# Turning the second half of the mixing blocks' merged tile by DMA, too

**Profile.** One profiled execution on the slowest core, in us unless ns is written; L12 is line 12 of the kernel. 1 busy time (PEld: TensorE's weight loads), 2 busy tenths in 40 slices (PEclk: granted clock), 3 DMA queues, 4 the chain that ended last, 5 costly groups with the idle time before them and its releaser, 6 DMA issues.

```text
span 1526.4 us, 18891 instructions
## 1 busy us (share of the span) xinstructions
PE 1518.8 (100%) x7139; PEld 1246.7 (82%) x7139; DVE 993.9 (65%) x1219; ACT 814.4 (53%) x1074; POOL 376.5 (25%) x410
## 2 busy tenths in 40 slices
PE   9999999999999999999999999999999999999999
PEld 7888888788888888888878888887888888788887
DVE  6566566665555656466766656568966666897664
ACT  6454455565444644357765454366375445637542
POOL 1443020014420344011101342023641011365001
PEclk9999999999999999999999999999999999999999
DMA  9684763267567674665536765664664466475454
GB/s 312 211 256 168 263 210 133 90 215 244 171 203 243 200 229 149 202 234 179 179 125 206 222 210 172 227 227 153 208 192 166 166 214 248 143 229 159 166 177 140
DMA packets 265944, 299.18 MB, mean 196 GB/s; under 512 B 84709, under 2 KB 179349, under 8 KB 265872
## 3 DMA queue, kind: packets, MB, share of 16 engines
q1 hardware_dynamic: 263248, 290.16, 57.9%
q0 software_dynamic: 2480, 8.03, 1.5%
q10 hardware_dynamic: 144, 0.03, 0.0%
HBM read 278.24 MB, written 1.07 MB: 183 GB/s over the span
## 4 chain that ended last, share of the span: by engine, by line
PE 90%; DVE 5%; ACT 3%; issue 1%; POOL 1%; DMA 0%; POOLq 0%; DVEq 0%; ACTq 0%
PE ACC L959 25%; PE ACC L966 25%; PE ACC L960 25%; PE ACC L887 1%; PE ACC L1160 1%; PE ACC L1162 1%; PE ACC L1161 1%; DVE WL L2628 1%; PE TB L984 1%; DVE YC L2640 1%; PE ZB L1124 1%; PE ACC L1257 1%; PE ACC L1259 1%; PE ACC L1258 1%; PE ACC L1050 1%
## 5 line engine op out<-in xcount | busy, mean ns | idle before, releaser
L2323 DVE TENSOR_TENSOR WL<-RAW,WH 128x2048 fp32r<-128x2048 f32 (+2 forms) x256 | 518.7, 2065 | 202.9 <-ACT WH L1552 201.8
L1552 ACT ACTIVATE WH<-RAW 128x2048 fp32r<-128x2048 f32 (+3 forms) x254 | 419.5, 1698 | 156.9 <-PE ACC L966 97.0
L959 PE MATMUL ACC<-WH,XH 128*128 128x512 f32 (+2 forms) x1272 | 491.1, 387 | 0.3 <-DVE XL L2352 0.2
L960 PE MATMUL ACC<-WH,XL 128*128 128x512 f32 (+2 forms) x1272 | 488.1, 385 | 0.0
L966 PE MATMUL ACC<-WL,XH 128*128 128x512 f32 (+2 forms) x1272 | 334.2, 384 | 0.0
L959 PEld LDWEIGHTS ACC<-WH,XH 128*128 128x128 f32 x1272 | 238.9, 188 | 52.0 <-issue 3.0
L960 PEld LDWEIGHTS ACC<-WH,XL 128*128 128x128 f32 x1272 | 238.9, 188 | 46.3
L966 PEld LDWEIGHTS ACC<-WL,XH 128*128 128x128 f32 x1272 | 236.2, 188 | 47.4
L1656 ACT ACTIVATE SIDE<-ACC,RX 128x256 f32<-128x256 f32 x88 | 41.3, 473 | 214.7 <-PE ACC L966 214.7
L2160 POOL COPY HID<-TURNED 128x512 uint16<-128x512 uint16 x88 | 113.6, 1335 | 162.6 <-DMA TURNED<-PLANES 162.6
L959 PE MATMUL ACC<-WH,HH 128*128 128x512 f32 x352 | 137.3, 390 | 0.0
(11 more groups left out here) (339 smaller groups left out, 1942.3 us busy)
## 6 DMA issues: line engine op xcount, KB each, us to landing
RAW<-w_in_in SPq DMA_DIRECT2D x66, 1024.0 KB, 6.8
RAW<-ffn_w_gate_in SPq DMA_DIRECT2D x42, 1024.0 KB, 5.1
RAW<-ffn_w_up_in SPq DMA_DIRECT2D x42, 1024.0 KB, 7.5
RAW<-ffn_w_down_in SPq DMA_DIRECT2D x32, 512.0 KB, 4.4
RAW<-ffn_w_down_in SPq DMA_DIRECT2D x16, 1024.0 KB, 6.6
RAW<-mlstm_w_in_in SPq DMA_DIRECT2D x16, 1024.0 KB, 6.9
RAW<-ffn_w_down_in SPq DMA_DIRECT2D x16, 768.0 KB, 5.7
RAW<-attn_w_in_in SPq DMA_DIRECT2D x12, 1024.0 KB, 7.1
```

The source lines that it names most:

```text
L959: nc.tensor.matmul(bank, lh, wh[:, i, :], start=first and i == 0, stop=False)
L960: nc.tensor.matmul(bank, ll, wh[:, i, :], start=False, stop=False)
L1552: nc.scalar.activation(WH[:, slot, lo:hi], RAW[:, slot, lo:hi], ACT.Copy).then_inc(hi_ready, 1)
L2323: nc.vector.tensor_tensor(WL[:, slot, lo:hi], RAW[:, slot, lo:hi], WH[:, slot, lo:hi].bitcast(F32), ALU.subtract).then_inc(lo_ready, 1)
```

**Starting point.**

- time before, median of 3 runs: 1527.6 us (1527.33 to 1528.03)
- the profiled execution's own time: 1528.3 us
- its span in the profile: 1526.4 us
- TensorE busy (PE): 1518.8 us, 100%
- VectorE busy (DVE): 993.9 us, 65%
- ScalarE busy (ACT): 814.4 us, 53%
- GpSimd busy (POOL): 376.5 us, 25%
- chain that ended last, by engine: PE 90%, DVE 5%, ACT 3%

**Computes.**

```python
h = rms_norm(x, norm_g[l])
p = h @ w_in[l]                       # 1024 -> 8776 columns: inputs and gates of three branches
y_a = short_conv_mixer(...)           # 512 -> 1024
y_b = sparse_attention_mixer(...)     # 512 -> 1024
y_c = pool_mixer(...)                 # 512 -> 1024
g = jax.nn.sigmoid(mgate.reshape(B, S, 3, D))
merged = g[:, :, 0] * y_a + g[:, :, 1] * y_b + g[:, :, 2] * y_c
x = x + merged @ w_o[l]
```

**Change tried.** The turns by DMA get an eighth name, `merged_end`, which shares the buffers of `merged`. After the last branch chunk GpSimd makes planes of XN's columns 512 to 1023, SyncE issues their DMA transposes after the loads of both out chunks, and GpSimd puts them together in YT once VectorE has read the first half out of it. ScalarE and VectorE split the second half from YT rather than from PSUM. The TensorE transposes go, and the hook that the out product calls for its second half is a wait for `merged_lo`.

```diff
-        MIX_TURNS = ("q", "k", "conv_in", "conv_gate", "pool_gate", "attn_gate", "merged")
+        MIX_TURNS = ("q", "k", "conv_in", "conv_gate", "pool_gate", "attn_gate", "merged", "merged_end")
+        MIX_PLANES["merged_end"] = MIX_PLANES["merged"]
+        MIX_TURNED["merged_end"] = MIX_TURNED["merged"]
...
@@ SyncE, mix2, after the loop over ORDER
+                turn("merged_end")
...
@@ TensorE, mix2
-                def merged(half):
-
-                    for g in (2 * half, 2 * half + 1):
-                        group(at.group % 2, at.group, lambda tok, kk: XN[:, tok, (2 * g + kk) * P:(2 * g + kk + 1) * P],
-                              (blocks_used, at.block + 1))
-                        at.group += 1
...
-                at.rounded += KD // 4
-                pe.wait_ge(merged_lo, 2 * (layer + 1))
-                out_product(lambda: merged(1))
+                pe.wait_ge(merged_lo, 4 * layer + 2)
+                out_product(lambda: pe.wait_ge(merged_lo, 4 * layer + 4))
...
@@ ScalarE, mix2
-                def merged():
-                    act.wait_ge(weights_used, at.chunk + 1)
+                def merged(half):
+                    if half == 0:
+                        act.wait_ge(weights_used, at.chunk + 1)
                     for g in range(2):
-                        act.wait_ge(hidden_merged, mix_turn(layer, "merged", g))
-                        nc.scalar.activation(XH[:, 2 * g:2 * g + 2, :], YT[:, 2 * g:2 * g + 2, :], ACT.Copy).then_inc(merged_hi, 1)
+                        act.wait_ge(hidden_merged, mix_turn(layer, "merged_end" if half else "merged", g))
+                        nc.scalar.activation(XH[:, 4 * half + 2 * g:4 * half + 2 * g + 2, :], YT[:, 2 * g:2 * g + 2, :],
+                                             ACT.Copy).then_inc(merged_hi, 1)
...
                     if kind == "out":
-                        activations((2, 3))
+                        merged(1)
                         out_tail()
...
@@ GpSimd, mix2
+                    elif name == "merged_end":
+                        pool.wait_ge(merged_lo, 4 * layer + 2)
...
                 turn("merged", mid[0])
+                pool.wait_ge(blocks_used, at.block + 25)
+                turn("merged_end", mid[1])
...
@@ VectorE, mix2
-                def merged():
+                def merged(half):
                     for g in range(2):
-                        dve.wait_ge(merged_hi, 2 * layer + g + 1)
-                        part = slice(2 * g, 2 * g + 2)
-                        nc.vector.tensor_tensor(XL[:, part, :], YT[:, part, :], XH[:, part, :].bitcast(F32), ALU.subtract).then_inc(merged_lo, 1)
+                        dve.wait_ge(merged_hi, 4 * layer + 2 * half + g + 1)
+                        part = slice(4 * half + 2 * g, 4 * half + 2 * g + 2)
+                        nc.vector.tensor_tensor(XL[:, part, :], YT[:, 2 * g:2 * g + 2, :], XH[:, part, :].bitcast(F32),
+                                                ALU.subtract).then_inc(merged_lo, 1)
...
                     if kind == "out":
-                        activations((2, 3))
+                        merged(1)
                         out_tail()
```

More of the change, by code:

```diff
@@ L324, in program @@
         YA = KT2[:, 1]
-        MIX_MERGED = dict(q=QM, k=KT2[:, 0], conv_in=CM, conv_gate=CM, pool_gate=YT, attn_gate=AGT, merged=YT)
+        MIX_MERGED = dict(q=QM, k=KT2[:, 0], conv_in=CM, conv_gate=CM, pool_gate=YT, attn_gate=AGT, merged=YT, merged_end=YT)
         def small(name, shape):
@@ L2026, in mix2 @@
                         split_next(SIZES[b + 1], (0,))
-                        merged()
+                        merged(0)
                         split_next(SIZES[b + 1], (1,))
```

**Forecast.** The prediction took TensorE as the bound (busy 1518.8 of 1526.4 us). Two blocks starting 8.7 us later add 17.4 us to 1527.6, smaller terms roughly cancelling: 1545 us, range 1540 to 1550.

**Effect.** Slower: a run takes 1.9% more time than it did.

The kernel became slower: 1556.47 us (1556.01 to 1556.99) against 1527.69 us of the kernel before beside it, a ratio of 1.0188 with a 95% interval of 1.0176 to 1.0201. That it is slower is beyond the noise; whether by more than 2% isn't settled by this interval. The direction was as forecast, but the loss is 28.8 us where 17.4 us had been forecast, and the time lies outside the range.

A forecast was written before the change was run, and what follows sets the result against it.

The forecast's parts named there:

- Where TensorE waits: Out product, at the second-half hook where the transposes stood (1240.33 us), with two first-half quarter products behind it; nothing wins time back.
- The length of the turn: Second half's turn by GpSimd and DMA: 11.1 us as for the first half, from 1238.6 to about 1249.8 us.
- slow matmuls behind the wait: Matmuls after TensorE's idle stretch may run slowly for a while: about 1 us a block.
- small savings: Short waits for WL in the out product vanish, about 1 us in all; with a slightly quicker turn, roughly cancel slow matmuls.
- the second turn's DMA would be quicker: Second half's turn in each mixing block: slightly quicker because no weight load runs beside it; no separate size given.
- the later start: Next matmul after the out product's hook moves from 1241.12 to 1249.8 us: 8.7 us later a block, 17.4 us for two.
- one way to a faster kernel: Second turn, under 2 us, gets through before TensorE reaches the hook; only transposes and waits go: 1525 us; faster 0.03.

**Why the prediction was right in direction and wrong in size.**

**The main cause.** The turn of the merged tile's second half (GpSimd copies into planes, DMA transposes, GpSimd copies back, roundings by ScalarE and VectorE) ends 14.06 us after its data are there, and TensorE stands still for it: 12.27 us in the first mixing block and 12.60 us in the second. That, and a lower clock behind each wait, replaced 0.8 us of transposes a block. When the wait was moved behind two more quarters of the out product and three VectorE splits of weights beside the turn were left out, the time fell from 1556.5 to 1529.7 us, against 1528.1 us for the kernel before.

**Where TensorE waits.** The prediction said that the wait stands in the out product after two of the four quarters that need only the tile's first half, and that nothing behind it wins the time back. That held: with the wait two quarters later alone the kernel took 1544.2 us, 12.3 us less, and the next matmul began at the same time as before that edit (1252.6 against 1252.8 us).

**The length of the turn.** The prediction took it from the first half's turn, 11.1 us from GpSimd's start to the last piece of XL, the remainder that the rounding leaves. This is the term that was mis-sized: it measured 14.0 us. The copies into planes took 8.4 us in place of 4.2 us; what follows them was 1.3 us shorter (5.6 against 6.9 us), mostly as the slow copies left time for the first planes to be transposed and put together before the last ones had landed. The failed step is to carry a GpSimd duration from one place to another without looking at VectorE there. The trace of before had it: beside the first half's turn VectorE ran two 128x1024 splits (1.5 us each for the two copies beside them, 0.6 us for the other two), in the place of the second it ran three 128x2048 splits, 6.69 us without a gap. A copy takes 0.61 us alone, 1.6 us beside 128x1024 instructions and 2.6 us beside 128x2048 ones. With the three splits left out the four copies took 2.29 us and the kernel 1543.9 us, 12.6 us less; with the splits cut in two the copies took 6.2 us and the kernel 1550.7 us. The Trainium skill, "SBUF — State Buffer", section "Who interferes with whom", says that a VectorE instruction with two SBUF inputs contends with a GpSimd instruction that reads SBUF, and that the ports they share are an exclusive lock, in which issue order decides who blocks. By that rule a copy waits out one VectorE instruction, and the runs agree: 2.6 us beside instructions of 2.3 to 2.7 us, 1.6 us beside those of half the length.

**The clock.** The prediction gave slow matmuls behind the wait about 1 us a block and let small savings cancel them. They cost 2.6 and 2.8 us: so much shorter was the work behind the two waits when TensorE was kept busy by 48 matmuls during each, and that kernel took 1550.1 us, 6.4 us less, some 1 us of it a lead from the start of the span. In the changed kernel the granted clock is 0.50 (1.2 GHz) for the 5.3 us behind the first wait; with TensorE kept busy it is 1.00 (2.4 GHz). The Trainium skill, "TensorE: Matmul & The Clock Gate", section "What's actually happening", says that the throttled clock is the default state and that activity releases it; the trace agrees, with matmuls 0.43 us apart behind the wait and 0.23 us apart later. The savings were smaller than thought: of the waits for the weights' remainder WL, put at about 1 us in all, the trace of before shows one of 0.21 us in the two out products. That the second turn's DMA would be quicker held, but for little: its transposes landed in 2.7 us, those of the first half's turn in 3.0 us (first block).

**The sum.** Per block 11.7 us by the later start (forecast 8.7 us), and 2.4 us by which the work from there to the next block's first matmul is longer (20.2 against 17.8 us; forecast about 0), is 14.1 us, twice 28.3 us; 28.8 us were measured. So of the 11.4 us by which the forecast loss was too small, the turn's length accounts for about 6 us and the clock for about 5 us.

**The other side.** The prediction named one way to a faster kernel, a second turn that takes under 2 us and so is through before TensorE needs it. It was far off: even without the splits beside it the turn took some 8 us.

**What to carry to other kernels.**

Taking 0.8 us of work off the bound engine pays only if what replaces it is ready when that engine comes by: compare the replacement's whole latency with the work that stands between the data and the wait, and look up where exactly in the code the wait stands. When a GpSimd duration is carried to another place, look at what VectorE runs there, since here each GpSimd copy waited out one VectorE instruction with two SBUF inputs, and the longer these are the more it waits. A long wait of TensorE also costs the matmuls behind it, here 2.6 and 2.8 us behind waits of some 12 us.

**What the runs showed of the hardware.**

GpSimd and VectorE went by turns, instruction by instruction: a 0.61 us copy took 2.6 us beside 128x2048 splits. The first of the three splits lost nothing (2.28 us), the second and third, which started while a copy stood before them, took 2.69 us each (7.51 us for three, 6.69 us without the copies). Cutting VectorE's instructions in two made the copies shorter (6.2 us for four in place of 8.4 us) at the price of VectorE's own time (9.05 us in place of 7.51 us).

The granted clock stayed at 1.00 through waits of 1.06 and 1.37 us and had fallen after waits of 5.3 us and more; the stretch at the lower level behind these waits lasted from about 3 us to about 6 us in these runs.
